# Projection, attention, output projection and expert routing of a one-layer hybrid encoder: bias split moved into the projection, finer waits between channel tiles, set-ups reordered

**Trace summary.** One profiled execution on the slowest core, in us unless ns is written; L12 is line 12 of the kernel. 1 busy time (PEld: TensorE's weight loads), 2 busy tenths in 40 slices (PEclk: granted clock), 3 DMA queues, 4 the chain that ended last, 5 costly groups with the idle time before them and its releaser, 6 DMA issues. The chain is left out here.

```text
span 3476.5 us, 63458 instructions
## 1 busy us (share of the span) xinstructions
PE 3059.7 (88%) x23034; PEld 2144.7 (62%) x23035; DVE 1894.6 (54%) x2693; ACT 1325.4 (38%) x1853; POOL 447.4 (13%) x606
## 2 busy tenths in 40 slices
PE   5988879999999678869399999999999999999968
PEld 3866657888888556557155545445455666666646
DVE  4355534444444367767354646446465566666655
ACT  3333323434434267635133333233334444444421
POOL 1022221111111220002200001100010000000021
PEclk8988889999999879979699999999999999999989
DMA  4122233333333410044476767567667998999973
GB/s 153 55 105 105 105 118 103 107 97 98 121 107 98 153 55 25 13 159 107 159 269 224 265 229 249 192 225 259 235 245 282 338 338 324 328 335 338 339 278 139
DMA packets 388520, 649.57 MB, mean 187 GB/s; under 512 B 44140, under 2 KB 140088, under 8 KB 387384
## 3 DMA queue, kind: packets, MB, share of 16 engines
q1 hardware_dynamic: 341480, 531.80, 43.5%
q10 hardware_dynamic: 21536, 65.02, 5.3%
q0 software_dynamic: 25424, 51.70, 4.6%
HBM read 539.05 MB, written 109.33 MB: 187 GB/s over the span
## 5 line engine op out<-in xcount | busy, mean ns | idle before, releaser
L1639 DVE TENSOR_TENSOR wrest<-wslot,whigh 128x2048 fp32r<-128x2048 f32 x264 | 586.9, 2285 | 10.7 <-ACT whigh L1556 10.0
L1556 ACT CAST whigh<-wslot 128x2048 fp32r<-128x2048 f32 x264 | 483.7, 1900 | 1.4 <-issue 1.4
L1850 PE MATMUL hc<-wslot,aTt 128*128 128x512 f32 x1024 | 455.9, 598 | 0.0
L1850 PEld LDWEIGHTS hc<-wslot,aTt 128*128 128x128 f32 x1024 | 186.8, 190 | 233.1 <-issue 212.6
L1798 PE MATMUL hc<-whigh,xparts 128*128 128x512 f32 x544 | 223.7, 411 | 0.0
L1799 PE MATMUL hc<-wrest,xparts 128*128 128x512 f32 x544 | 216.8, 399 | 0.0
L1800 PE MATMUL hc<-whigh,xparts 128*128 128x512 f32 x544 | 216.3, 398 | 0.0
L270 ACT COPY N<-pb 128x256 f32<-128x256 f32 x288 | 107.3, 373 | 278.3 <-PE pb L401 258.5
L1560 ACT ACTIVATE sig<-glu 128x512 f32<-128x512 f32 (+1 forms) x80 | 50.6, 632 | 408.7 <-DVE glu L1651 339.7
L2635 PE MATMUL zp<-u_high,winh 128*128 128x512 f32 x432 | 180.5, 418 | 18.5 <-DVE winr L2457 18.5
L1806 PE MATMUL hc<-whigh,xparts 128*128 128x512 f32 x480 | 196.3, 409 | 0.0
(11 more groups left out here) (405 smaller groups left out, 5951.3 us busy)
## 6 DMA issues: line engine op xcount, KB each, us to landing
wslot<-in_w SPq DMA_DIRECT2D x192, 2048.0 KB
expert_out<-zeros ACTq DMA_DIRECT2D x15, 2048.0 KB, 7.7
scan_ops<-res SPq DMA_DIRECT2D x8, 2048.0 KB, 10.1
opt<-scan_ops SPq DMA_DIRECT2D x64, 256.0 KB, 3.2
expert_out<-yo ACTq DMA_DIRECT2D x64, 256.0 KB, 7.3
win<-in_w_in SPq DMA_DIRECT2D x27, 512.0 KB, 4.0
byhead<-scan_ops SPq DMA_DIRECT2D x128, 64.0 KB, 2.7
wslot<-in_w_ple_gate SPq DMA_DIRECT2D x4, 2048.0 KB
```

Source lines behind the costliest of these rows:

```text
L1556: nc.scalar.copy(part_of(w_high[c], h), part_of(w[c], h)).then_inc(high_made, 1)
L1639: nc.vector.tensor_tensor(part_of(w_rest[c], h), part_of(w[c], h), part_of(w_high[c], h), ALU.subtract).then_inc(rest_made, 1)
L1850: return nc.tensor.matmul(hc[c][:], aT[:, q, :], w[c][:, q, :], start=False, stop=(q == ND - 1))
```

**Starting point.**

- time, median of 3: 3476.63 us (3471.65 to 3477.21)
- the profiled execution: 3477.96 us, span 3476.5 us
- mean granted TensorE clock: 0.933 of full
- TensorE matmul busy: 3059.7 us, 88%
- VectorE busy: 1894.6 us, 54%

**Reference program.**

```python
u = rmsnorm(h, norm_mix_g[i])
z = u @ w_in[i]                        # 1024 x 3456: RWKV columns, then q, k, v of 4 attention heads
o_rw = rwkv7_bidirectional(z_rw, ...)  # shift, decays, rates, kk, scan in two directions, group norm
    # bonus = sum(r * mean(k_dir) * r_k) * v
o_da = diff_attention(z_q, z_k, z_v, ...)   # QK-RMSNorm, ALiBi, (A1 - lam * A2) V, RMSNorm
    # lam = exp(sum(lq1 * lk1)) - exp(sum(lq2 * lk2)) + lambda_init
h = h + concat([o_rw, o_da]) @ w_out[i]
m = rmsnorm(h, norm_ffn_g[i])
h = h + moe(m, ...)                    # top 4 of 32 experts: (swiglu(x @ w1[e] + b1[e])) @ w2[e] + b2[e]
h = h + rmsnorm(p[i] @ w_ple[i]) * sigmoid(h @ w_ple_gate[i])
```

**Patch.**

- Projection: GpSimd's sums of the next tile wait each for the last reader of its own buffer in place of the bonus product; that product and its store move one slot later, TensorE's sums for it (`bonus`) too; VectorE makes the first two weight remainders before it waits for the per-channel parameters. The bias split runs here, on GpSimd, in space that `res` uses later.
- Attention: the first head's squares come before the lambda and gain work, its four spread halves go to four banks that the scores use later, and the lambda arithmetic moves to round 7 of the preparation.
- Output projection: tile 0 is normed, gated and split between parts of the weight split, and its matmuls wait for one eighth of the weight at a time.
- Experts: the first expert's number is worked out in five short steps, so that its weight loads do not wait for the table; the scatters of the last two token tiles, not one, come after the block's start.

```diff
--- before.py
+++ after.py
...
-        adone = lambda name: A0.n + A(name)
+        adone = A
         vdone = lambda name: V0.n + V(name)
+        spread_to = lambda new, i, n: side[:] if new else ps[i][:, half(n)]
...
-                if i:
-                    line(f"rest{i}", pool.tensor_tensor(b_rest[:], b_rest[:], b_part[:], ALU.subtract))
-                    pool.wait_ge(b_stored, i * 16)
-                line(f"part{i}", pool.tensor_copy(b_part[:], b_rest[:]))
-                pool.dma_start(biases[:, i, :], b_part[:]).then_inc(b_stored, 16)
             for h in range(DA_HEADS):
...
             line = Line(dve, dves, V0)
-            dve.wait_ge(par, 16 * 9)
-            for m in maps:
-                line(f"p{m}", nc.vector.tensor_tensor_reduce(
-                    lam_in[:, 2 * m, :], lam_in[:, 2 * m, :], lam_in[:, 2 * m + 1, :], 1.0, 0.0,
-                    ALU.mult, ALU.add, lam[:, m:m + 1]))
             dve.wait_ge(made, 1)
             line("fcopy", nc.vector.tensor_copy(dist[0][:], far[:]))
...
                     dve.wait_ge(pes, M(f"xq{n}_{new}"))
+                    if not new:
+                        dve.wait_ge(acts, adone("gq"))
                     line(f"q{n}_{new}", nc.vector.scalar_tensor_tensor(
-                        out=qn[new % 2][:, half(n)], in0=zq[:, half(n)], scalar=gains[:, 0:1], in1=side[:],
+                        out=qn[new % 2][:, half(n)], in0=zq[:, half(n)], scalar=gains[:, 0:1], in1=spread_to(new, 0, n),
                         op0=ALU.mult, op1=ALU.mult))
                 if c in (4, 5) and new is not None:
                     n = c - 4
                     dve.wait_ge(pes, M(f"xk{n}_{new}"))
                     line(f"kn{n}_{new}", nc.vector.scalar_tensor_tensor(
-                        out=kn[new % 2][:, half(n)], in0=zk[:, half(n)], scalar=gains[:, 1:2], in1=side[:],
+                        out=kn[new % 2][:, half(n)], in0=zk[:, half(n)], scalar=gains[:, 1:2], in1=spread_to(new, 1, n),
                         op0=ALU.mult, op1=ALU.mult))
+                if c == 7 and new == 0:
+                    for m in maps:
+                        line(f"p{m}", nc.vector.tensor_tensor_reduce(
+                            lam_in[:, 2 * m, :], lam_in[:, 2 * m, :], lam_in[:, 2 * m + 1, :], 1.0, 0.0,
+                            ALU.mult, ALU.add, lam[:, m:m + 1]))
+                    dve.wait_ge(acts, adone("e1"))
+                    line("lamd", nc.vector.tensor_tensor(lam[:, 4:5], lam[:, 3:4], lam[:, 2:3], ALU.subtract))
+                    line("lamn", nc.vector.tensor_scalar(lam[:, 5:6], lam[:, 4:5], -LAMBDA_INIT, None, ALU.add))
 
         @block.scalar
         def _(act):
-            line = Line(act, acts, A0)
-            act.wait_ge(dves, V0("p1"))
-            for m in maps:
...
@@ -843,6 +829,10 @@
                         line(f"r{n}{new}", nc.scalar.activation(inv[:, i, :, :].rearrange("p t m -> p (t m)"),
                                                                 side[:, i * 2 * QT:(i + 1) * 2 * QT], ACT.Sqrt,
                                                                 bias=k.eps[:, 0:1], scale=1.0 / QK))
+                    if not new:
+                        act.wait_ge(par, 16 * 9)
+                        line("gq", nc.scalar.mul(gains[:, 0:1], gains[:, 0:1], QK ** -0.5))
+                        line("go", nc.scalar.mul(gains[:, 2:3], gains[:, 2:3], 1.0 - LAMBDA_INIT))
                 if c == 3 and old is not None:
                     st = stats[old % 2]
                     line(f"ort{old}", nc.scalar.activation(st[:, :, ROOT], st[:, :, ROOT], ACT.Sqrt,
...
@@ -926,11 +920,11 @@
                 if c in (2, 3, 4, 5) and new is not None:
                     i, n = divmod(c - 2, 2)
                     pe.wait_ge(acts, adone(f"bk{new}")) if i else pe.wait_ge(dves, vdone(f"bq{new}"))
-                    if c > 2:
+                    if c > 2 and new:
                         pe.wait_ge(dves, vdone({3: f"q0_{new}", 4: f"q1_{new}", 5: f"kn0_{new}"}[c]))
                     for j in range(NT // 2):
                         here = slice((n * NT // 2 + j) * P, (n * NT // 2 + j + 1) * P)
-                        last = nc.tensor.matmul(side[:, j * P:(j + 1) * P], spread[i][:, here], k.ident[:],
+                        last = nc.tensor.matmul(spread_to(new, i, n)[:, j * P:(j + 1) * P], spread[i][:, here], k.ident[:],
                                                 start=True, stop=True)
                     last.then_inc(pes, 1)
                 if c in (6, 7) and old is not None:
@@ -954,7 +948,7 @@
                     if old is not None:
                         pe.wait_ge(acts, adone(f"oT{n}_{old}"))
                     else:
-                        pe.wait_ge(acts, adone(f"v0_{new}")) if n else pe.wait_ge(dves, vdone(f"kn1_{new}"))
+                        pe.wait_ge(acts, adone(f"v0_{new}" if n else f"rk{new}"))
                     for j in range(NT // 2):
                         first = (n * NT // 2 + j) * P
...
 
             act.wait_ge(early_once, 64)
+            y_root(0)
+            split_w(range(3))
+            affine(0)
+            split_w(range(3, 6))
+            high(0)
+            split_w(range(6, ND))
             for r in rounds:
...
+            center(0)
+            norm_y(0)
+            split_w(range(4))
+            gate_y(0)
+            split_w(range(4, 6))
+            rest(0)
+            split_w(range(6, ND))
             for r in rounds:
...
                 if t:
                     pe.wait_ge(dves, V(f"h.{t - 1}"))
                 for n in range(ND):
+                    if not t and not h:
+                        pe.wait_ge(dves, V(f"wrest{n}.0"))
                     for a, b in ((oh, wo_high), (oh, wo_rest), (orest, wo_high)):
                         last = nc.tensor.matmul(hp[:, half(h)], a[s][:, n, :], b[:, n, half(h)],
                                                 start=(n == 0 and a is oh and b is wo_high),
...
                     pe.wait_ge(once, 48)
                 if on_tile(r):
                     mix(r, 0)
+                if r == 0:
+                    turn_y(1)
                 if on_tile(r - 1):
                     turn(r - 1)
                 if on_tile(r):
@@ -1354,7 +1366,7 @@
                     count(r - 2)
                 if on_tile(r - 1):
                     logits(r - 1)
...
                 sp.dma_start(bias[c][:], row(biases, e).rearrange("o s f -> (o s) f")[:, bcols]
                              ).then_inc(w_loaded[c], 16)
 
-            sp.wait_ge(table_made, 1)
-            e = entry(sp, EXPERT, 0, 0, EXPERTS - 1)
+            sp.wait_ge(table_step, TS("first_i"))
+            e = sp.value_load(e_first[0:1, 0:1], min_val=0, max_val=EXPERTS - 1)
             for c in range(SLOTS):
                 load(c, e)
+            sp.wait_ge(table_made, 1)
             with sp.Fori(1, EXPERTS) as i:
                 first = entry(sp, FIRST, i, 1, BLOCKS - 1)
...
             pool.iota(expert_i[:], [[1, EXPERTS]], base=0, channel_multiplier=0).then_inc(plan_made, 1)
             pool.iota(lane_i[:], [[0, 1]], base=0, channel_multiplier=1).then_inc(plan_made, 1)
             pool.memset(all_ones[:], 1.0).then_inc(plan_made, 1)
-            for q in range(TOP_K):
-                pool.indirect_dma_start(row_token, bass.IndirectOffsetOnAxis(ap=there[:, NT - 1, q:q + 1], axis=0),
-                                        token[:, NT - 1:NT], None).then_inc(scattered, 16)
+            for t in (NT - 2, NT - 1):
+                for q in range(TOP_K):
+                    pool.indirect_dma_start(row_token, bass.IndirectOffsetOnAxis(ap=there[:, t, q:q + 1], axis=0),
+                                            token[:, t:t + 1], None).then_inc(scattered, 16)
             for h in range(2):
                 pool.dma_start(xg[0:1, h * HALF:(h + 1) * HALF], m[0:1, h * HALF:(h + 1) * HALF]).then_inc(tail_stored, 16)
...
                 line("cnt", nc.vector.tensor_copy(cnt[:], hc[5][:, 0:EXPERTS]))
+                line("much", nc.vector.scalar_tensor_tensor(out=much[:], in0=cnt[:], scalar=float(P), in1=left[:],
+                                                            op0=ALU.is_gt, op1=ALU.mult))
+                line("most", nc.vector.tensor_reduce(most[:, 0:1], much[:], AX.X, ALU.max))
+                line("count_up", ts(most[:, 1:2], most[:, 0:1], -1.0, float(EXPERTS), ALU.mult, ALU.add))
+                line("first_f", nc.vector.scalar_tensor_tensor(out=most[:, 0:1], in0=most[:, 0:1], scalar=0.0,
+                                                               in1=most[:, 1:2], op0=ALU.is_gt, op1=ALU.mult))
+                line("first_i", nc.vector.tensor_copy(e_first[:], most[:, 0:1]))
...
         norm = sb("knorm", [P, 2 * NT])
         rate = [sb(f"rate{d}", [P, T]) for d in dirs]
         soft, acc = sb("soft", [P, T]), sb("accl", [P, T])
+        res_at = (nc.sbuf_base + 31) // 32 * 32
         res = [sb(f"res{d}", [P, 4, T]) for d in dirs]
```

(103 more changed lines are left out.)

66 lines of the change are left out of this document (23 added, 43 removed).

**Outcome.** The edit saved 3.0% of the run time.

The changed kernel takes 3372.5 us (3368.01 to 3373.97, 4 runs) beside 3476.92 us (3471.65 to 3483.49) of the kernel before on the same chip: ratio 0.9697, 95% interval 0.9678 to 0.9716. The profiled execution has a span of 3370.3 us, and the mean granted clock rose from 0.933 to 0.948.

The account below looks back on a forecast made before the run. TensorE was taken to set the pace and stall in the projection; serial gains 52 + 8 + 8 + 20 + 4 + 9 = 101 us, less 6 us for new waits, gave 3382 us, range 3352 to 3422.

Parts of the forecast that it names:

- The waits taken off: Projection: TensorE's stalls for the squares (37.4 us) and the bonus input (15.3 us) both go, 52 us.
- the squares' wait: Projection, tiles 1 to 3: finer waits let GpSimd's sums start while VectorE still ends the tile before; 37.4 us stall goes.
- The clock: Projection: the clock, granted at 0.8 to 0.9 in slices 2 to 5, comes back with the stalls, 8 us.
- The first remainders: Before the first projection tile: two remainders no longer wait for the parameters; about 8 of TensorE's 18.5 us go.
- Attention: Attention's start: squares need only q and k loads, landing some 15 us earlier, and four banks end turns; 20 us in all.
- The output projection: Output projection: first matmuls, before behind the whole weight split, come earlier, of which 4 us last.
- The experts: First expert: its 9.5 us wait for the bias slot, behind the weight loads in the queue, goes; 9 us.
- The 6 us kept back for new waits: Projection: new waits in the tightened projection keep some of the gain, put at 6 us.
- The strongest way to slower: Projection: VectorE's wait for the later bonus delays remainders over 14 us in each of three tiles; 3484 us; slower 0.03.
- The bias split: Projection: GpSimd's split of the biases lands in slack of the first tiles and costs nothing.

**Why the prediction was right, and where its terms were off.**

The prediction was 3382 us (3352 to 3422), and 3372.5 us was measured. The direction, the place and most of the size were right. The terms of the parts add up to 101 us, and the profiled span is 106.2 us shorter. That this is so close is in part luck: the clock gave 11 us more than its term, the experts' set-up 8 less, and attention's term came out by misses in its parts that cancel.

**The main cause.** Of 106 us less in the profiled span, 72 are won in the projection, between its first and its last matmul: 417.6 us before, 345.7 after. With only the projection's waits and bonus slots put back as they were, the kernel took 3441.9 us, ratio 0.9913 to the kernel before where the whole change has 0.9697, and the stretch was 417.8 us again. Before, GpSimd began the next channel tile's sums when the bonus store had landed; with the old waits put back the profile says `POOL rkv <- DMA bonus<-bon`, 97.6 us in three waits. That store stood in the sync engine's list behind a weight load that waits for a projection tile, and behind two stores of 2 MB: in the kernel before one bonus product was made at 214.0 us, its store was issued at 225.75 and landed at 237.5, and GpSimd's sums began at 237.66. For the sums VectorE waited, 73 us, and for VectorE's squares, which TensorE sums for a norm, TensorE waited 37.4 us.

**The waits taken off: 52 predicted, 52.6 measured.** This term held. It has two separate parts. With the bonus alone back in its old slots the kernel took 3397.9 us (ratio 0.9788), and only TensorE's four waits of 3.8 us for the bonus input came back; the three of 12 to 13 us for the squares stayed away.

**Why the squares' wait goes: the step is right in its result, not in its reason.** The prediction said that the sums now start while VectorE still ends the tile before. They do, but it isn't needed. With all three sums held until the bonus product, the first of them starting 10.8 us later, TensorE was busy for the whole 67 us of one tile's period, and the kernel took 3367.0 us (ratio 0.9694). What counted was not to wait for the bonus store.

**The clock: 8 predicted, 19.3 measured.** This was mis-sized most. The prediction took the clock as a small extra to the idle time. But the same matmuls had 365.0 busy us before and 345.7 after. In the kernel before, a wait of only 3.8 us is followed by 3.8 us at a granted clock of 0.50, TensorE's 1.2 GHz level, and 4 us at 0.84; it stood at 1.00, the 2.4 GHz level, ahead of the wait. With just those four short waits put back, 15.2 us of waiting brought 8.9 us of slower work. The kernel before had what was needed for this: one tile's period, with its two waits, kept TensorE busy for 72.67 us with 292 matmul records, and an undisturbed stretch at a clock of 1.00 had 191 in 43.00 us. An estimate from these two is 7 us less in a period and some 20 in three. The Trainium skill, "TensorE: Matmul & The Clock Gate", section "Part 1: The HAM clock gate", says that an idle TensorE falls back to half of its clock; the trace agrees, with a stretch at 0.50 behind each of the seven waits.

**The first remainders: 8 predicted, 8.7 measured.** TensorE's first projection matmul moved from 79.88 to 71.16 us. The wait for the per-channel parameters was behind VectorE's second remainder then, where it harms nobody. This is read from the two traces; no run isolates it.

**Attention: 20 predicted, 20.3 measured, by parts that were not those predicted.** The prediction put the landing of the loads of q and k, all that the squares need, some 15 us earlier, which leaves some 5 us for the four banks. TensorE's wait for the squares fell by 9.0 us, from 25.10 to 16.15: before, k had landed 9.0 us ahead of the start of the squares, and there was no more to gain. The spread from its first matmul to the scores fell by 7.5 us, from 15.1 to 7.65. The other 4.0 us are a gain that the prediction did not have: they come from the bias split's move out of attention. Beside GpSimd's split VectorE's lambda step on 128x1 took 5.83 us, where it takes 0.16 in the changed kernel, and its copy for the spread 2.72 us, where it takes 0.69. This is read from the two traces; no run isolates it. With one bank in place of four the stretch from the first spread matmul to the scores was 15.1 us again. The whole time of that run, 3374.1 us (ratio 0.9697), doesn't resolve what remains of it at the end. From the last projection matmul to the first of the output projection it took 997.1 us, and 991.3 to 994.8 us in the traces with four banks, so how much of the 7.5 us lasts stays open, and it is probably less than all.

**The output projection: 4 predicted, 2.6 measured.** Its first matmul gained 8.4 us and its last lost 5.8 of it. VectorE started the second token tile's remainder 102.9 us earlier than before, where the whole stage was shifted by 102.4. So the first tile came early and the second did not. No run isolates this. The stretch from attention's first scores to the first matmul of the output projection varied from 268.4 to 271.8 us in the seven traces with the changed output projection, beside 279.5 before, so the term is known to some 2 us only.

**The experts: 9 predicted, 1.0 measured.** This step failed. The prediction took off the 9.5 us wait for the bias slot and left the rest of the set-up where it was. Had it stayed there, some 8 us would have come: before, the first rows' input `xparts` was ready 65.4 us behind the last matmul of the output projection, and the first expert product came at 73.3. But in the changed kernel that input was ready only at 71.8, and ended last. The weight loads started 17.4 us earlier within the stage. The scatters, now eight in one row where there had been four, took a median of 14.0 us to land in place of 3.7, and the fetch of the rows behind them was issued 7.4 us later. With the loads held until the table, the same eight scatters took 8.6 us, and the first product came 69.5 us behind the last matmul of the output projection; with the second-last tile's scatters put back it came 69.0 us behind. The changed kernel has it at 72.3, and four other kernels with the same experts' code at 70.0 to 71.3. So this part gained 1.0 to 3.3 us, and single traces don't show whether either half alone would do better. The times, 3368.7 and 3368.4 us with ratios 0.9698 and 0.969, are the changed kernel's within their intervals. The Trainium skill, "DMA: Bandwidth & Descriptors", section "Issuing engines are not separate DMA queues", says that transfers started by the sync engine and by GpSimd run on the same DMA engines and interleave; the traces agree, with 14.0 beside 8.6 us for the same eight scatters with the loads early and held. It isn't the only cause: with the loads held, the third and the fourth scatter took 7.2 and 7.7 us and had landed before any load was issued, where four in a row had taken 2.7 to 4.8. Why stays open.

**The 6 us kept back for new waits** weren't needed: the projection has no new wait of TensorE. The strongest way to slower, in which the moved bonus delays the weight remainders, did not occur either; VectorE was busy for 53 of 67 us of a period, and its remainders came in time. The bias split, which the prediction called free in the projection, was: with the old waits the stretch took 417.8 us with the split in it and 417.6 without.

**What to carry to other kernels.**

Look for waits on the landing of a store where the reader's own buffer is not the one being stored, and ask where the store stands in its queue: a store in the middle of an in-order list of loads and stores lands behind what stands ahead of it, here 23.5 us after its data was made. Price a repeated stall of a busy TensorE by the busy time of the same matmuls with and without it, not by its idle time alone; here seven waits of 53 us cost 19 more at the clock, and four short ones of 15.2 us cost 8.9. When a wait is to be taken off, look for what lands next behind it, and for whether the new, earlier transfers run into small ones on the critical path.

**What was not expected of the hardware.**

Each wait of 3.8 us brought the granted clock from 1.00 to 0.50. Four such waits, 15.2 us, cost 8.9 us of slower work; with the three longer ones, 53.1 us of waits cost 19.0. Behind a wait of 12.1 us TensorE worked at a granted clock of 0.50 for 7.4 us more; a matmul of 512 columns took 0.63 us there and 0.39 at 1.00.

Small transfers landed later the more stood beside them. The scatters took a median of 3.7 us when four stood in a row ahead of the weight loads, 8.6 for eight with the loads held until the table, and 14.0 for eight with 2 MB weight loads issued from 2.9 us behind the first of them on. Loads of 2 KB behind them took 3.6, 9.9 and 16.1 us.

VectorE's steps beside a GpSimd step grew: one on 128x1 took 5.83 us beside GpSimd's 7.01 us of the bias split, where the same step alone takes 0.16.
